# A two-block FP32 transformer kernel: reordered start, block junctions and side work, and ten unused unit-matrix matmuls at the front

**Profiler page.** How to read it: one execution, slowest core, us unless ns; L and a number is a source line. 1 busy time by engine, 2 the same in 40 slices (tenths; PEclk the granted TensorE clock), 3 DMA queues, 4 the chain that set the end, 5 groups by cost and what they waited for, 6 DMA issues and landing times.

```text
span 2063.4 us, 23442 instructions
## 1 busy us (share of the span) xinstructions
PE 1999.3 (97%) x10061; PEld 1689.5 (82%) x10061; DVE 1030.2 (50%) x938; ACT 726.2 (35%) x773; POOL 152.9 (7%) x203
## 2 busy tenths in 40 slices
PE   6999999999999999999999799999999999999998
PEld 5878888888888888898887688888888878888886
DVE  3437577754443333367775643343363555343335
ACT  3354463343332231344554332231341233232222
POOL 1000132010100000031000300000020011000001
PEclk9999999999999999999999999999999999999999
DMA  5311212122233222332222132332223333322231
GB/s 180 102 41 62 82 62 82 62 103 100 95 103 102 102 94 89 102 97 80 78 67 82 62 107 98 102 102 82 101 81 103 98 96 103 102 102 88 95 102 62
DMA packets 98006, 188.44 MB, mean 91 GB/s; under 512 B 3982, under 2 KB 16288, under 8 KB 97920
## 3 DMA queue, kind: packets, MB, share of 16 engines
q1 hardware_dynamic: 93888, 176.17, 25.6%
q0 software_dynamic: 3744, 10.21, 1.8%
q10 hardware_dynamic: 288, 0.79, 0.1%
HBM read 184.01 MB, written 2.10 MB: 90 GB/s over the span
## 4 chain that ended last, share of the span: by engine, by line
PE 87%; DVE 6%; ACT 3%; POOL 1%; DMA 1%; issue 1%; SPq 0%; POOLq 0%; ACTq 0%; DVEq 0%
PE ps L727 51%; PE ps L905 11%; PE ps L739 5%; PE ps L697 4%; PE ps L764 4%; PE ps L1149 2%; PE ps L1155 1%; PE ps L1009 1%; PE ps L1103 1%; PE ps L933 1%; PE ps L1174 1%; ACT arena L1674 1%; PE ps L1298 1%; DVE w_lo L2056 1%; PE ps L961 1%
## 5 line engine op out<-in xcount | busy, mean ns | idle before, releaser
L1815 DVE TENSOR_TENSOR w_lo<-w_raw,w_hi 128x2048 fp32r<-128x2048 f32 x126 | 288.7, 2292 | 714.0 <-ACT w_hi L1350 713.9
L1350 ACT ACTIVATE w_hi<-w_raw 128x2048 fp32r<-128x2048 f32 x126 | 241.5, 1916 | 820.5 <-PE ps L727 684.2
L727 PE MATMUL ps<-a_hi,w_hi 128*128 128x512 f32 x928 | 361.1, 389 | 0.0
L727 PE MATMUL ps<-a_lo,w_hi 128*128 128x512 f32 x928 | 361.1, 389 | 0.0
L727 PE MATMUL ps<-a_hi,w_lo 128*128 128x512 f32 x928 | 361.0, 389 | 0.0
L727 PE MATMUL ps<-w_hi,h_hi 128*128 128x512 f32 x592 | 230.4, 389 | 0.7 <-DVE h_lo L1859 0.7
L727 PE MATMUL ps<-w_hi,h_lo 128*128 128x512 f32 x592 | 230.3, 389 | 0.0
L727 PE MATMUL ps<-w_lo,h_hi 128*128 128x512 f32 x592 | 230.3, 389 | 0.0
L727 PEld LDWEIGHTS ps<-a_hi,w_hi 128*128 128x128 f32 x928 | 174.2, 188 | 36.1
L727 PEld LDWEIGHTS ps<-a_lo,w_hi 128*128 128x128 f32 x928 | 174.2, 188 | 36.0
L727 PEld LDWEIGHTS ps<-a_hi,w_lo 128*128 128x128 f32 x928 | 174.2, 188 | 36.0
(11 more groups left out here) (355 smaller groups left out, 3282.3 us busy)
## 6 DMA issues: line engine op xcount, KB each, us to landing
w_raw<-in_w_ff SPq DMA_DIRECT2D x32, 1024.0 KB, 5.2
w_raw<-in_mlp_w_up SPq DMA_DIRECT2D x32, 1024.0 KB, 5.3
w_raw<-in_mlp_w_down SPq DMA_DIRECT2D x32, 1024.0 KB, 5.1
w_raw<-in_w_in SPq DMA_DIRECT2D x26, 1024.0 KB, 5.1
w_raw<-in_attn_w_qkv SPq DMA_DIRECT2D x12, 1024.0 KB, 5.2
w_raw<-in_conv_w_in SPq DMA_DIRECT2D x12, 1024.0 KB, 5.2
w_raw<-in_w_proj_gla SPq DMA_DIRECT2D x4, 1024.0 KB, 5.0
w_raw<-in_w_out SPq DMA_DIRECT2D x4, 1024.0 KB, 5.0
```

What stands on the lines that cost most here:

```text
L727: last = mm(ps[:, bank0 + j], left, right, start=(k == 0 and x == 0), stop=(k == QUAD * quads - 1 and x == 2), skip_group_check=halves)
L1350: nc.scalar.activation(w_hi[:, s], w_raw[:, s], ACT.Copy).then_inc(hi_ready, 1)
L1815: tt(w_lo[:, s], w_raw[:, s], w_hi[:, s].bitcast(F32), ALU.subtract).then_inc(lo_ready, 1)
```

**Old kernel.**

| what | value |
|---|---|
| time, median of 3 runs | 2068.15 us (2068.0 to 2068.42) |
| the profiled execution: its own time, its span | 2065.21 us, 2063.4 us |
| busy: PE, PE weight loads, DVE, ACT, POOL | 1999.3, 1689.5, 1030.2, 726.2, 152.9 us |
| mean granted TensorE clock | 0.996 |
| idle of PE before the transpositions, start of the kernel to 60 us | 19.0 us in 3 waits, the longest 14.0 |
| the same at the junction h_mlp1 (1120 to 1260 us) | 10.0 us in 1 wait |

**Reference program.**

```python
def first_block(x, ...):
    h = rms_norm(x, norm_mix)
    sb_q, sb_k, sb_v, g_q, g_k, g_v, g_out, g_low, gate_sb, gate_gla = split(h @ w_in)
    o_sb = stick_breaking_attention(sb_q, sb_k, sb_v)            # 8 heads of 64
    log_a = log_sigmoid(g_low @ w_gate_up + b_gate_up) / 16
    o_gla = rms_norm(gla_chunked(g_q, g_k, g_v, log_a)) * silu(g_out)   # 4 heads
    mix = sigmoid(gate_sb) * (o_sb @ w_proj_sb) + sigmoid(gate_gla) * (o_gla @ w_proj_gla)
    x = x + mix @ w_out
    x = x + square(relu(rms_norm(x, norm_mlp) @ w_ff1)) @ w_ff2
    return rms_norm(x, norm_final)

def second_block(x, ...):            # layer 0: diff_attention, layer 1: short_conv
    for i in range(2):
        h = rmsnorm(x, norm_mixer_pre[i])
        m = diff_attention(h, w_qkv, w_o, ...) if i == 0 else short_conv(h, w_in, conv_w, w_out)
        x = x + rmsnorm(m, norm_mixer_post[i])
        h = rmsnorm(x, norm_mlp_pre[i])
        x = x + rmsnorm(square(relu(h @ w_up[i])) @ w_down[i], norm_mlp_post[i])
    return x
```

**Change tried.** At the start, x and the first weight quads are loaded in turns (x tiles 0 and 1, quad 0, x tiles 2 and 3, quad 1), the constants are loaded in parts and later, and all engines take the first two tiles through before the last two. The first product is cut into passes, each waiting only for the operand it reads. Ten matmuls of the unit matrix by itself are issued before the first transposition. At the junctions, waits for split halves are set to the number that is read (3 for 4, 7 for 8); in h_mlp0 and h_mix1 tile 3 is transposed earlier. At h_mlp1 the products of the last projection are ordered by token tile, and the additions and weight splits around them are moved. In the attention stages, some evacuations move from ACT to DVE or change places with weight splits.

```diff
...
         def tile_bank(name, i, half):
             if name == "h":
-                return 2 * i + half
+                return 4 + 2 * (i % 2) + half
...
             w_in = w["w_in"][0]
-            for i in range(TT):
-                sp.dma_start(x_tm[:, i], w["x"][0, P * i:P * (i + 1), :]).then_inc(x_in[i], 16)
-            stream("sb_qk", cols(w_in, C_SBQ))
+            p = ph["sb_qk"]
+            for half in range(2):
+                for i in (2 * half, 2 * half + 1):
+                    sp.dma_start(x_tm[:, i], w["x"][0, P * i:P * (i + 1), :]).then_inc(x_in[i], 16)
+                load_quad(p, 0, 0, half, cols(w_in, C_SBQ))
+            load(p, 1, 1, cols(w_in, C_SBQ))
...
             pstep(nc.gpsimd.memset(halves, -0.5))
-            dma(tmp[:, 0:P], w["shape_consts"][:, K_CAUSAL:K_CAUSAL + P]).then_inc(consts_in, 16)
-            dma(masks_f, w["shape_consts"][:, K_MASKS:K_ALL]).then_inc(consts_in, 16)
...
             refine_tiles("h")
+            dma(consts[:, K_ID + P:K_STRICT + P], w["shape_consts"][:, K_ID + P:K_STRICT + P]).then_inc(consts_in, 16)
+            dma(tmp[:, 0:P], w["shape_consts"][:, K_CAUSAL:K_CAUSAL + P]).then_inc(consts_in, 16)
+            dma(masks_f, w["shape_consts"][:, K_MASKS:K_ALL]).then_inc(consts_in, 16)
...
             def begin_h():
                 p, name = ph["sb_qk"], "h"
-                for i in range(TT):
-                    turn_tile(name, i)
-                    if i == TT - 2:
-                        pe.wait_ge(lo_ready, p.q + 1)
-                        pe.wait_ge(turned_lo, turn_base[name] + 4)
-                        multiply_half(a_hi, a_lo, slot_of(p, 0, 0), 4 * (p.b % 2), 0, range(0, 2))
-                multiply_half(a_hi, a_lo, slot_of(p, 0, 0), 4 * (p.b % 2), 0, range(2, 4))
+                s0, s1, bank0 = slot_of(p, 0, 0), slot_of(p, 0, 1), 4 * (p.b % 2)
+                turn_tile(name, 0)
+                turn_tile(name, 1)
+                pe.wait_ge(hi_ready, p.q + 1)
+                pe.wait_ge(turned_hi, turn_base[name] + 4)
+                half_pass(s0, 0, bank0, 0, 0)
+                pe.wait_ge(turned_lo, turn_base[name] + 4)
+                half_pass(s0, 0, bank0, 0, 1)
+                turn_tile(name, 2)
+                pe.wait_ge(lo_ready, p.q + 1)
+                half_pass(s0, 0, bank0, 0, 2)
+                turn_tile(name, 3)
+                pe.wait_ge(turned_hi, turn_base[name] + 8)
+                half_pass(s0, 0, bank0, 1, 0)
                 pe.wait_ge(turned_lo, turn_base[name] + 8)
-                multiply_half(a_hi, a_lo, slot_of(p, 0, 0), 4 * (p.b % 2), 1).then_inc(quad_done, 1)
+                half_pass(s0, 0, bank0, 1, 1)
+                half_pass(s0, 0, bank0, 1, 2).then_inc(quad_done, 1)
                 pe.wait_ge(lo_ready, p.q + 2)
-                multiply(a_hi, a_lo, slot_of(p, 0, 1), 1, 4 * (p.b % 2), 2, False, True).then_inc(quad_done, 1)
-
-            def begin(name, p):
+                multiply(a_hi, a_lo, s1, 1, bank0, 2, False, True).then_inc(quad_done, 1)
+
+            def begin(name, p, early=False):
                 bank0 = 4 * (p.b % 2)
                 s0, s1 = slot_of(p, 0, 0), slot_of(p, 0, 1)
                 pe.wait_ge(hi_ready, p.q + 1)
-                pe.wait_ge(turned_hi, turn_base[name] + 4)
+                pe.wait_ge(turned_hi, turn_base[name] + 3)
                 half_pass(s0, 0, bank0, 0, 0, (0, 1))
...
                 pe.wait_ge(banks_free, after_block[name])
                 turn_tile(name, 2)
+                if early:
+                    turn_tile(name, 3)
                 pe.wait_ge(lo_ready, p.q + 2)
                 half_pass(s1, 1, bank0, 0, 2)
-                turn_tile(name, 3)
-                pe.wait_ge(turned_hi, turn_base[name] + 8)
+                if not early:
+                    turn_tile(name, 3)
+                pe.wait_ge(turned_hi, turn_base[name] + 7)
                 half_pass(s0, 0, bank0, 1, 0)
...
             pe.wait_ge(ident_in, 16)
+            for _ in range(10):
+                mm(ps[:, 0, 0:P], ident, ident, start=True, stop=True, skip_group_check=True)
             begin_h()
...
             for j in range(TT):
                 rest(0, j, (6,))
             pe.wait_ge(lo_ready, p.q + 2)
-            for j in range(TT - 1):
-                rest(1, j, (4, 5))
+            rest(1, 0, (4, 5))
             o_turn(7, DIFF_OUT)
+            rest(1, 0, (6,))
+            rest(1, 1, (4, 5))
             pe.wait_ge(ot_low, 8)
-            for j in range(TT):
-                last = rest(0, j, (7,))
-            last.then_inc(quad_done, 1)
-            rest(1, 0, (6, 7)).then_inc(tile_done, 1)
+            rest(0, 0, (7,))
+            rest(1, 0, (7,)).then_inc(tile_done, 1)
+            rest(0, 1, (7,))
             rest(1, 1, (6, 7)).then_inc(tile_done, 1)
-            rest(1, 2, (6, 7)).then_inc(tile_done, 1)
+            rest(0, 2, (7,))
+            rest(0, 3, (7,)).then_inc(quad_done, 1)
+            rest(1, 2, (4, 5, 6, 7)).then_inc(tile_done, 1)
             rest(1, 3, (4, 5, 6, 7)).then_inc(quad_done, 1)
             turn_tile("h_mlp1", 0)
+            pe.wait_ge(banks_free, p.b + 1)
             turn_tile("h_mlp1", 1)
             begin("h_mlp1", ph["mlp1"])
...
             def begin_h():
-                for s_ in range(TT + 3):
-                    if s_ < TT:
-                        act.wait_ge(x_in[s_], 16)
-                        square("h", 0, s_, x_tm)
-                    if s_ == 3:
-                        first_split(0)
-                    if s_ >= 3:
-                        high("h", s_ - 3)
+                def stat(i):
+                    act.wait_ge(x_in[i], 16)
+                    square("h", 0, i, x_tm)
+
+                stat(0)
+                stat(1)
+                high("h", 0)
+                first_split(0)
+                high("h", 1)
+                stat(2)
+                stat(3)
+                high("h", 2)
                 first_split(1)
-
-            def junction(name, mid_split, last_split):
+                high("h", 3)
+
+            def junction(name, mid_split, last_split, early_split=lambda: None):
                 tile0, kind, add, adds, turn_, _ = junctions[name]
                 def moved(i):
...
                     return
                 moved(0)
                 moved(1)
+                early_split()
...
-            act.dma_start(consts[:], w["shape_consts"][:, 0:K_STRICT + P]).then_inc(ident_in, 16)
+            act.dma_start(consts[:, K_ID:K_ID + P], w["shape_consts"][:, K_ID:K_ID + P]).then_inc(ident_in, 16)
...
-            part_move(0, 0)
-            part_move(0, 1)
...
-            body(ph["w_o"], 0, 0)
-            junction("h_mlp1", lambda: None, held_split("w_o", 0))
+            junction("h_mlp1", lambda: None, held_split("w_o", 0), lambda: split(ph["w_o"], 0, 0, 0))
...
             def begin_h():
-                for s_ in range(2, TT + 3):
-                    if s_ == 3:
-                        first_split(0)
-                    if s_ <= TT + 1:
-                        scaled("h", 0, s_ - 2)
-                    if s_ >= 3:
-                        low("h", s_ - 3)
+                scaled("h", 0, 0)
+                scaled("h", 0, 1)
+                low("h", 0)
+                low("h", 1)
+                scaled("h", 0, 2)
+                first_split(0)
+                scaled("h", 0, 3)
+                low("h", 2)
+                low("h", 3)
                 first_split(1)
-            def junction(name, move, rows, mid_split, last_split):
+            def junction(name, move, rows, mid_split, last_split, early=lambda: None, late_split=lambda: None):
                 tile0, kind, add, adds, turn_, _ = junctions[name]
...
                 moved(0)
                 moved(1)
+                early()
...
                 low(name, 1)
+                late_split()
                 moved(3)
...
-            for i in range(TT):
-                dve.wait_ge(x_in[i], 16)
             dve.wait_ge(mix_row_in, 16)
             begin_h()
...
+            def gla_high(i):
+                for half in range(2):
+                    dve.wait_ge(turned, turn_base["o_gla"] + 2 * i + half + 1)
+                    src = ps[:, 6 - 2 * (i % 2) + half].rearrange("p (a b) -> p a b", a=4)
+                    for n in range(2):
+                        last = ts(a_hi[:, 4 * half + n:4 * half + 4:2, P * i:P * (i + 1)], src[:, n:4:2],
+                                  gains[:, G_GLA + n:G_GLA + n + 1], None, ALU.mult)
+                    last.then_inc(turned_hi, 1)
+
             def gla_low(i):
                 for half in range(2):
-                    dve.wait_ge(turned_hi, turn_base["o_gla"] + 2 * i + half + 1)
+                    dve.wait_ge(turned_hi, turn_base["o_gla"] + max(4, 2 * i + half + 1))
...
+            def part_move(j):
+                dve.wait_ge(part_bank, j + 1)
+                nc.vector.tensor_copy(y_tm[:, j, 0:NBLK], ps[:, j]).then_inc(part_out, 1)
...
```

(70 more changed lines are left out.)

**After the run.** The kernel now needs 1.2% less time.

| | before | changed |
|---|---|---|
| time, median | 2068.28 us (2068.0 to 2069.26, 4 runs) | 2042.12 us (2041.21 to 2043.18, 4 runs) |
| profiled execution: own time, span | 2065.21, 2063.4 us | 2042.84, 2041.1 us |
| PE busy | 1999.3 us | 2002.3 us |
| PE idle (span less busy) | 64.1 us | 38.8 us |
| mean granted TensorE clock of the profiled execution | 0.996 | 0.996 |

The ratio of the times is 0.9876, with a 95% interval of 0.986 to 0.9892: 26.2 us less, where 15 had been forecast.

A forecast was written before the change was run, and what follows sets the result against it. The prediction took TensorE to bound the kernel, busy 1999.3 us of a 2063.4 us span. Start 6.5, h_mlp1 4, other junctions 2 and attentions 2.5 summed to 15 us less, so 2053 us, range 2046 to 2061 us.

The forecast's parts named there:

- TensorE is the bound and only its waits can be had: Whole kernel: TensorE is busy 1999.3 of 2063.4 us, no product is removed, so only its 64.1 us idle can shrink.
- The start gives 6.5 us: Kernel start: loads in turns bring weight at about 11 us, first pass at 15.5, new waits of 2 to 3; gain 6.5.
- The ten matmuls are worth at most about 1 us: Kernel start: they run while TensorE waits for the first scaled tile, cost nothing; raising the clock earlier gives at most 1 us.
- The junction h_mlp1 gives 4 us: At the 10.0 us wait: 2.29 us split and 2.20 us addition leave, 1.2 us enters, part returns; gain 4 us.
- The other junctions give 2 us: Junctions other than h_mlp1: they wait 3.9 us for high halves; looser waits give 2 us.
- The two attentions give 2.5 us: Reordered attention stages: waits sum to some 14 us; moving some steps onto VectorE gives perhaps 2.5 us.
- The places add up: Whole kernel: gains at separate places add, since TensorE is in line at each; sum 15 us.
- The slower side: Attention steps: later VectorE splits and evacuations delay TensorE about 2.3 us in ten places, some 2076 us; chance of slower 0.03.

**Why the prediction had the direction right and the size wrong.**

The main cause of the 26.2 us is idle time of TensorE that went away, not work: in the traces it idled 64.1 us before and 38.8 us after, while its busy time grew by 3.0 us, which makes 22.3 us; the other 3.9 us go with its clock. The greatest part went at three places. The forecast was 15 us, so 11 us too little, and the measured 2042.1 us lies below the range of 2046 to 2061 us. Each of the three places was confirmed by a kernel with that part alone:

| part | forecast, us less | changed kernel's trace | alone, in its trace | alone, median of runs |
|---|---|---|---|---|
| start | 6.5 | 8.9 | 8.9 at the first 512-column product | 9.7 |
| junction ahead of the second block's first MLP (h_mlp1) | 4 | 7.1 | 7.05 at the junction | 7.3 |
| differential attention | a share of 2.5 | 5.4 | 5.6 in that stage | 7.5 |

At the end of their traces the three lie 7.9, 5.1 and 4.8 us ahead, as the clock fell at other places in each. The three medians add up to 24.5 us. The changed kernel, timed again beside the kernel before, lay 26.5 us below it (2042.2 against 2068.7 us), and the 2.0 us left are what the traces give the other junctions. Step by step:

**TensorE is the bound and only its waits can be had.** Right for the traces. The waits of its transpositions for a scaled tile alone fell from 29.0 to 6.0 us.

**The start gives 6.5 us.** The mechanism was right, the term too small: 8.9 us in this pair of traces, 7.7 against the quickest start of an execution with the old order. The weight quad was expected at about 11 us and its split began at 10.87 us; the first product was expected at about 15.5 us and began at 13.90 us; and the waits between the passes were put at 2 to 3 us and took 0.5 and 0.7 us. The error is in these two, 1.6 and about 1.3 us. Of these 2.9 us 0.5 came back before the first 512-column product: the transpositions of two tiles stand between it and the first product now, of one before.

**The ten matmuls are worth at most about 1 us.** About right. They run from 4.58 to 8.89 us, before the first tile is ready, and the transpositions behind them take 1.09 us for eight instead of 1.94. But TensorE then waits for ScalarE and VectorE for longer: the first product starts 0.6 us sooner and no more. Sixteen transpositions in a row raise the clock as well, just in time for the first product. Without the ten the changed kernel took 2042.28 us against 2042.22 us in one set of runs and 2044.40 against 2042.12 us in another; the medians of all 8 and 8 are 1.1 us apart. 0.5 to 0.6 us of that are shown at the start; whether the ten have a part in the rest stays open.

**The junction h_mlp1 gives 4 us.** By the traces the step that missed most: 7.1 us. The prediction took a VectorE split of 2.29 us and an addition of 2.20 us out of the chain and put 1.2 us in, 3.3 us. From the release of the weight slot to the first transposition the kernel before needed 16.8 us (1139.35 to 1156.12), the changed one, from the second tile's last product, 9.9 us (1123.18 to 1133.05): 6.9 us. The 3.6 us between have two causes. The VectorE split could only start when ScalarE had made the high half, 1.93 us more in the same chain. And the first tile's square and reciprocal root, 2.2 us behind the additions in the kernel before (1146.54 to 1148.77), now run beside the second tile's last products and the additions. Against that, 2.5 us of additions stand between the release and the first tile's scaling (1123.18 to 1125.71) where 0.6 us stood beside the whole block's, 0.7 us more than the 1.2 us that were allowed. The product that releases the chain was ready 1.9 us sooner (2.6 had been expected), and 1.7 us came back behind the first transposition, about what the prediction allowed for (2 us). It had that down as waits for later tiles. From there to the 87th of ScalarE's 164 weight splits the changed kernel took 27.5 us in both of its traces, the kernel before 25.8: in the first trace mostly as slower matmuls (1.2 us more busy, at half clock), in the second mostly as waits (1.5 us more idle).

**The other junctions give 2 us.** Right in size: 1.0 us at h_mlp0, 0.5 each at h_conv and h_mlp2. The 3.9 us of waits for high halves on which it was based were misread as theirs alone: 1.7 us of them stand at h_mlp1, and the others have 0.7 us each, which became nothing at h_mlp0 and 0.2 us at h_conv and h_mlp2.

**The two attentions give 2.5 us.** Too little: 4.4 us in the traces. The differential attention gave 5.4 us; five waits of 7.0 us in all, the longest 2.5 us for an evacuation in ScalarE's queue, became two of 2.3 us there. By medians it missed most of all: with the new orders of this stage alone the kernel took 7.5 us less. The first block's attention gave nothing: its waits moved from 134 us (2.1 us) and others to 154.6 us (2.5 us), and behind that one the clock stood at half for a while; its balance was -1.0 us in one trace of the changed kernel and 0.5 us in the other (leads of 8.8 and 9.3 us at the two ends). What each of its reorderings does was not tried.

**The places add up.** Right for the traces: 8.9 - 1.0 + 1.0 + 5.4 + 7.1 + 1.0 = 22.4 us against 22.3 us between the spans.

**A term that the sum didn't have.** The last 3.9 us (26.2 less 22.3) are not in the pair of traces. The sum was taken from a profiled execution with a mean granted clock of 0.996 and subtracted from the median of others: that execution lay 3.1 us below its kernel's median, and the changed kernel's 0.7 us above. Of the 21 runs of the kernel before in the experiments, 18 had a mean clock of 0.992 to 0.994; all 8 of the changed kernel had 0.996 to 0.998. One thousandth of 2068 us is 2.1 us of TensorE's time, so two to three thousandths below the traced execution's 0.996 are worth 4 to 6 us at most, an estimate (TensorE also idles in such stretches) that the 3.9 us fit. Runs of equal clock agree with the traces: at 0.996 the kernel before took 2065.2 to 2065.6 us (3 runs) and the changed one 2042.8 to 2043.2 us (4 runs), 22.5 us apart. A likely reason, not shown, is that fewer long waits leave fewer occasions for the clock to fall. In the eight traces every fall ahead of the kernel's end stood in or behind a wait. It fell in all three traces that have the 10.0 us wait at h_mlp1, and in all five with the 3.1 us wait that took its place. Behind waits of 1.9, 2.1 and 2.5 us, and once at a pair of 1.5 and 1.0 us, it fell in some executions and not in others. Which waits cost most in the usual execution of the kernel before stays open, as its only trace is one of the quick ones.

The Trainium skill, TensorE: Matmul & The Clock Gate, in the section "Part 1: The HAM clock gate (the "warmup" mystery)", says that the lower rate is the default which activity lifts, and that the number of slow matmuls at a kernel's start varies from run to run. The traces agree: with one and the same start, TensorE did 12 matmuls from 24 to 26 us in one execution and 20 in another. In the middle of the kernel the same thing shows: one and the same program did 48 matmuls in one execution and 67 in another in the same 10 us. The section "HAM oscillation — how this bites in real kernels" of the same page of the Trainium skill tells how waits of about 3 to 5 us between bursts of matmuls put the clock back each time. The traces agree for the 3.1 us wait, behind which the clock fell in all five traces that have it; but it also fell behind shorter ones, of 1.9 to 2.5 us, in some executions, and for those the measured traces decide.

**The slower side.** That the moved steps on VectorE would hold TensorE up in ten places, to 2076 us, didn't happen; the new waits for VectorE outside the junctions were one of 2.5 us in the first block and one of 1.4 us in the differential attention, beside one of 1.4 us that took the place of a 1.9 us wait for ScalarE.

**What to carry to other kernels.**

When a chain of waits is to be shortened, list every link that leaves it, on all engines, back to the release that starts it: a split made in two halves on two engines counts twice. On an engine that is 97% busy, idle time that goes is worth nearly its full length (here 25.3 us of it gave 22.3 us), and somewhat more in the median of runs where the clock may fall behind it. Unused matmuls in front gain little if the next steps then wait for another engine (here 0.5 to 0.6 us at the start). Take the base for a sum from the same execution as its rows, and compare the mean granted clocks of the timed runs before trusting a single trace's total. Where a kernel's runs fall into two groups, pool all of them before saying what a small change is worth.

**What was not expected of the hardware.**

The granted clock fell to 1.2 GHz behind TensorE waits of 1.9, 2.1 and 2.5 us, in some executions and not in others of the same stretch, while it fell in every trace at the waits of 3.1 and 10.0 us: from 448 to 456 us it was 0.79 with 39 matmuls in one and 1.00 with 54 in another, with 6.10 us busy in both. Busy time doesn't show such a stretch; the number of instructions beside it does. And ten FP32 matmuls of 128 by 128 appear as 20 instructions and took 4.2 to 4.6 us in three traces, while a transposition of the same size is one instruction.
